# A decoder block on eight cores: norm reciprocals in four parts, and the last two half tiles' roots with columns on partitions

### Which function is being tuned?

```python
def rms_norm(x, g):
    y = x * lax.rsqrt(jnp.mean(x * x, axis=-1, keepdims=True) + EPS)
    return y * g
...
x = x + ga1 * (merged @ w_out[l])
h = rms_norm(x, g_ffn[l]) * (1 + sc2) + sh2
g_part, u_part = jnp.split(h @ w_ffn_in[l], 2, axis=-1)
x = x + ga2 * ((jax.nn.silu(g_part) * u_part) @ w_ffn_out[l])
...
return rms_norm(x, g_final)
```

### What does the change do?

`rstd_of` writes its reciprocal to the PSUM bank in four parts of 128 columns, each with a lower priority than before (a higher number), and the scheduler's cost of the root is 1.3 us higher. For the two half tiles at the end, `rstd_short` replaces it: squares are the stationary operand and a column of ones the moving one, so that the sums come out with tokens on partitions, two columns for 256 tokens; root and reciprocal act on these; the reciprocals are put on diagonals of 128 x 128 blocks, and a matmul with ones spreads them to all partitions. The last three chunks' squares go to that matmul without an addition into `ACC`. A root of one element is placed behind the last SiLU, the last SiLU and product are cut in two halves, and the first half tile's finish is placed between the fifth and sixth chunk of the second one.

```diff
-        def rstd_of(total, n, sd, slack, b, in_psum):
+        def rstd_of(total, n, sd, slack, b):
...
-                 reads=[pv_(b), EPSC.iv()], writes=[d.iv(o, o + n)], cost=act_us(n))
-            P.op("dve", lambda e: e.reciprocal(out=bank(b)[:, 0:n] if in_psum else d[o + n, o + 2 * n], in_=d[o, o + n]),
-                 reads=[d.iv(o, o + n)], writes=[pv_(b)] if in_psum else [d.iv(o + n, o + 2 * n)], cost=0.1 + n * 0.0066)
+                 reads=[pv_(b), EPSC.iv()], writes=[d.iv(o, o + n)], cost=act_us(n) + 1.3)
+            for i in range(0, n, 128):
+                P.op("dve", lambda e, i=i: e.reciprocal(out=bank(b)[:, i:i + 128], in_=d[o + i, o + i + 128]),
+                     reads=[d.iv(o + i, o + i + 128)], writes=[pv_(b)], cost=0.9, prio=P.prio + 8)
+
+        def rstd_short(srcs, n, sd, b, late):
+            nk = n // 128
+            d, o = sd
+            last = len(srcs) - 1
+            for m, (t, a) in enumerate(srcs):
+                P.op("pe", [lambda e, m=m, t=t, a=a, i=i: e.matmul(bank(b)[:, i:i + 1], lhsT=t[a + i * 128, a + (i + 1) * 128],
+                                                                   rhs=ONESF.t[:, 0:1], start=(m == 0 and i == 0),
+                                                                   stop=(m == last and i == nk - 1), skip_group_check=True) for i in range(nk)],
+                     reads=[ONESF.iv(), t.iv(a, a + n)], writes=[pv_(b)], cost=0.25 * nk)
+            P.op("act", lambda e: e.activation(out=d[o, o + nk], in_=bank(b)[:, 0:nk], func=AF.Sqrt, bias=EPSC.t[:], scale=1.0 / D),
...
+            P.op("dve", lambda e: e.reciprocal(out=d[o + 8, o + 8 + nk], in_=d[o, o + nk]),
...
+            P.op("dve", lambda e: e.tensor_tensor(out=d[o + 512, o + 512 + n].rearrange("p (i t) -> p i t", i=nk),
+                                                  in0=IDENT.t[:].rearrange("p (o t) -> p o t", o=1).to_broadcast([128, nk, 128]),
+                                                  in1=d[o + 8, o + 8 + nk].rearrange("p (i o) -> p i o", o=1).to_broadcast([128, nk, 128]),
+                                                  op=ALU.mult),
...
+            P.op("pe", [lambda e: e.matmul(bank(b)[:, 0:n], lhsT=ONESF.t[:], rhs=d[o + 512, o + 512 + n], start=True, stop=True)],
+                 reads=[ONESF.iv(), d.iv(o + 512, o + 512 + n)], writes=[pv_(b)], cost=4 * n / 2400 + 0.1, lat=late)
...
-        def ff_in(j, jl, tt):
+        def ff_in(j, jl, tt, cuts=(0, 512)):
...
+            for c0, c1 in zip(cuts, cuts[1:]):
...
+                P.op("act", lambda e, c0=c0, c1=c1: e.activation(out=SG[o + c0, o + c1], in_=bank(bs[0])[:, c0:c1], func=AF.Silu),
...
+                P.op("dve", lambda e, c0=c0, c1=c1, m0=m0, n=n: e.tensor_tensor(out=MG[m0, m0 + n], in0=bank(bs[1])[:, c0:c1], in1=SG[o + c0, o + c1],
...
-            out_of(3, 3, 0, 256, every, False)
-            out_of(4, 3, 256, 256, every, True)
-            finish_tile(3, 0, 256, 3, (6, 7))
-            finish_tile(3, 256, 256, 4, every)
+            P.op("act", lambda e: e.activation(out=RS[512, 513], in_=EPSC.t[:], func=AF.Sqrt), reads=[EPSC.iv()], writes=[RS.iv(512, 513)],
+                 cost=1.5, after=(P.last["act"],))
+            out_of(3, 3, 0, 256, every, ("pool",) * 6 + ("dve",) * 2)
+            how = ("pool",) * 5 + (None,) * 3
+            out_of(4, 3, 256, 256, every[:5], how)
+            finish_tile(3, 0, 256, 3, (0, 1))
+            more = out_of(4, 3, 256, 256, every[5:], how)
+            finish_tile(3, 256, 256, 4, every, more)
```

More of the change, by code:

```diff
@@ new lines, in rstd_of @@
+            for i in range(0, n, 128):
[11 more added lines that the diff above has]
+            P.op("act", lambda e: e.activation(out=d[o, o + nk], in_=bank(b)[:, 0:nk], func=AF.Sqrt, bias=EPSC.t[:], scale=1.0 / D),
+                 reads=[pv_(b), EPSC.iv()], writes=[d.iv(o, o + nk)], cost=0.3)
+            P.op("dve", lambda e: e.reciprocal(out=d[o + 8, o + 8 + nk], in_=d[o, o + nk]),
+                 reads=[d.iv(o, o + nk)], writes=[d.iv(o + 8, o + 8 + nk)], cost=0.16)
+            P.op("dve", lambda e: e.tensor_tensor(out=d[o + 512, o + 512 + n].rearrange("p (i t) -> p i t", i=nk),
+                                                  in0=IDENT.t[:].rearrange("p (o t) -> p o t", o=1).to_broadcast([128, nk, 128]),
+                                                  in1=d[o + 8, o + 8 + nk].rearrange("p (i o) -> p i o", o=1).to_broadcast([128, nk, 128]),
+                                                  op=ALU.mult),
+                 reads=[IDENT.iv(), d.iv(o + 8, o + 8 + nk)], writes=[d.iv(o + 512, o + 512 + n)], cost=0.1 + n / 900)
+            P.op("pe", [lambda e: e.matmul(bank(b)[:, 0:n], lhsT=ONESF.t[:], rhs=d[o + 512, o + 512 + n], start=True, stop=True)],
+                 reads=[ONESF.iv(), d.iv(o + 512, o + 512 + n)], writes=[pv_(b)], cost=4 * n / 2400 + 0.1, lat=late)
@@ L900, in square_add @@
                  reads=[X.iv(a0, a1)], writes=[SQ.iv(o, o + n)], cost=act_us(n, 0))
+            if addeng is None:
+                return (SQ, o)
             P.op(addeng, lambda e: e.tensor_tensor(out=ACC[acc, acc + n], in0=ACC[acc, acc + n], in1=SQ[o, o + n], op=ALU.add),
@@ L922, in second_norm @@
             sb = 6 + tt % 2
-            rstd_of((ACC, (tt % 2) * 512), 512, (RS, ro), 1.5, sb, True)
+            rstd_of((ACC, (tt % 2) * 512), 512, (RS, ro), 1.5, sb)
             P.prio = pos[0] + (16 if tt in (1, 2) else 9)
@@ L971, in ff_in @@
             sgn[0] += 1
[L972 to L976, removed]
+            for c0, c1 in zip(cuts, cuts[1:]):
+                n = c1 - c0
+                m0 = jl * 2048 + tt * 512 + c0
+                P.op("act", lambda e, c0=c0, c1=c1: e.activation(out=SG[o + c0, o + c1], in_=bank(bs[0])[:, c0:c1], func=AF.Silu),
+                     reads=[pv_(bs[0])], writes=[SG.iv(o + c0, o + c1)], cost=act_us(n, 0))
+                P.op("dve", lambda e, c0=c0, c1=c1, m0=m0, n=n: e.tensor_tensor(out=MG[m0, m0 + n], in0=bank(bs[1])[:, c0:c1], in1=SG[o + c0, o + c1],
+                                                                               op=ALU.mult),
+                     reads=[pv_(bs[1]), SG.iv(o + c0, o + c1)], writes=[MG.iv(m0, m0 + n)], cost=dve_us(n, 1, True))
         def ff_out(nj, tt, co, lo, n):
@@ L991, in build_program, with finish_tile @@
         outs = []
-        def finish_tile(tt, lo, n, i, on_dve=()):
+        def finish_tile(tt, lo, n, i, on_dve=(), more=()):
             ro = (i % 2) * 1024
@@ L996, in finish_tile @@
             sb = 6 + i % 2
-            on_bank = len(on_dve) == 8 or n == 512
-            rstd_of((ACC, (i % 2) * 512), n, (RS, ro), 1.5 if n == 512 else 0.0, sb, on_bank)
+            if n == 512:
+                rstd_of((ACC, (i % 2) * 512), n, (RS, ro), 1.5, sb)
+            else:
+                rstd_short([(ACC, (i % 2) * 512)] + list(more), n, (RS, ro), sb, 0.0 if len(on_dve) == 8 else 1.5)
+            if n < 512 and len(on_dve) < 8:
+                P.op("act", lambda e: e.activation(out=RS[ro + 768, ro + 768 + n], in_=bank(sb)[:, 0:n], func=AF.Copy),
+                     reads=[pv_(sb)], writes=[RS.iv(ro + 768, ro + 768 + n)], cost=act_us(n))
             P.prio = pos[0] + (14 if n == 512 else 1)
@@ L1001, in finish_tile @@
                 a0, a1 = xi(tt, co, lo, n)
-                rs = bank(sb)[:, 0:n] if on_bank else RS[ro + n, ro + 2 * n]
-                io = dict(reads=[X.iv(a0, a1), pv_(sb) if on_bank else RS.iv(ro + n, ro + 2 * n), cst_iv], writes=[X.iv(a0, a1)])
+                rs = bank(sb)[:, 0:n]
+                io = dict(reads=[X.iv(a0, a1), pv_(sb), cst_iv] + ([RS.iv(ro + 768, ro + 768 + n)] if n < 512 and len(on_dve) < 8 else []),
+                          writes=[X.iv(a0, a1)])
                 if n == 512 or co in on_dve:
                     P.op("dve", lambda e, co=co, a0=a0, a1=a1: e.scalar_tensor_tensor(
-                            out=X[a0, a1], in0=X[a0, a1], scalar=cst(O_GFIN + co), in1=rs, op0=ALU.mult, op1=ALU.mult), cost=dve_us(n), **io)
+                            out=X[a0, a1], in0=X[a0, a1], scalar=cst(O_GFIN + co), in1=rs, op0=ALU.mult, op1=ALU.mult), cost=dve_us(n, 1, True), **io)
                 else:
@@ L1009, in finish_tile @@
                          reads=[X.iv(a0, a1), cst_iv], writes=[X.iv(a0, a1)], cost=act_us(n), prio=P.prio - 8)
-                    P.op("pool", lambda e, a0=a0, a1=a1: e.tensor_tensor(out=X[a0, a1], in0=X[a0, a1], in1=rs, op=ALU.mult),
-                         cost=pool_us(n), **io)
+                    P.op("pool", lambda e, a0=a0, a1=a1: e.tensor_tensor(out=X[a0, a1], in0=X[a0, a1], in1=RS[ro + 768, ro + 768 + n], op=ALU.mult),
+                         reads=[X.iv(a0, a1), RS.iv(ro + 768, ro + 768 + n)], writes=[X.iv(a0, a1)], cost=pool_us(n))
                 if co % 2 == 1:
@@ L1050, in build_program, with out_of @@
                 load_fo(jl, j)
-            def out_of(i, tt, lo, n, cos, end):
+            def out_of(i, tt, lo, n, cos, ends=("pool",) * 8):
```

(18 more changed lines are left out.)

### Where does the old version spend its time?

How to read it: one execution, slowest core, us unless ns; L and a number is a source line. 1 busy time by engine, 2 the same in 40 slices (tenths; PEclk the granted TensorE clock), 3 DMA queues, 4 the chain that set the end, 5 groups by cost and what they waited for, 6 DMA issues and landing times.

```text
span 1037.1 us, 15487 instructions; the slowest of 8 cores (1030.9 to 1037.1 us)
## 1 busy us (share of the span) xinstructions
PE 969.0 (93%) x5578; PEld 451.0 (43%) x5578; DVE 578.2 (56%) x823; ACT 387.7 (37%) x596; POOL 208.1 (20%) x282
## 2 busy tenths in 40 slices
PE   0599999999999999999989999999999999999993
PEld 0454444444444444444434444444444444444443
DVE  0447868685869786868876512244212243253656
ACT  3466545454545454545357611100111100234233
POOL 3000213132121211113554210000100001113213
PEclk9999999999999999999989999999999999999997
DMA  9970563665362533123702352200522203020222
GB/s 205 192 206 1 82 103 40 105 104 82 53 130 86 122 115 48 22 41 51 123 10 32 51 82 41 40 1 1 92 41 41 41 1 57 15 82 1 82 82 82
DMA packets 44650, 72.25 MB, mean 70 GB/s; under 512 B 19600, under 2 KB 21904, under 8 KB 42528
## 3 DMA queue, kind: packets, MB, share of 16 engines
q0 software_dynamic: 21600, 45.36, 27.7%
q1 hardware_dynamic: 22976, 25.91, 8.0%
HBM read 108.15 MB, written 8.45 MB: 112 GB/s over the span
## 4 chain that ended last, share of the span: by engine, by line
PE 80%; DVE 8%; DMA 4%; issue 3%; ACT 3%; POOL 1%; DVEq 0%; ACTq 0%; POOLq 0%
PE psum L967 29%; PE psum L586 27%; PE psum L980 14%; PE psum L909 5%; DMA wadaB<-w_ada_l 4%; DVE rden L763 3%; PE psum L738 3%; PE psum L714 1%; DVE cv L661 1%; DVE nrm L764 1%; DVE pT L726 1%; PE psum L469 1%; DVE cv L669 1%; DVE nrm L766 0%; DVE u L649 0%
## 5 line engine op out<-in xcount | busy, mean ns | idle before, releaser
L586 PE MATMUL psum<-h,ws 128*128 128x512 bf16 (+1 forms) x1744 | 370.0, 364 | 5.1 <-ACT kT L597 1.4
L967 PE MATMUL psum<-h,fws 128*128 128x512 bf16 x1408 | 307.1, 380 | 0.0
L586 PEld LDWEIGHTS psum<-h,ws 128*128 128x128 bf16 x1744 | 160.1, 98 | 182.0 <-issue 29.5
L967 PEld LDWEIGHTS psum<-h,fws 128*128 128x128 bf16 x1408 | 138.1, 98 | 169.1 <-issue 5.1
L975 DVE TENSOR_TENSOR mg<-psum,sg 128x512 bf16<-128x512 f32 x88 | 60.7, 690 | 198.6 <-PE psum L967 193.7
L972 ACT ACTIVATE sg<-psum 128x512 bf16<-128x512 f32 x88 | 52.4, 596 | 308.6 <-PE psum L967 300.0
L980 PE MATMUL psum<-mg,fwo 128*128 128x512 bf16 (+1 forms) x760 | 153.1, 363 | 1.0 <-DVE mg L975 1.0
L763 DVE RECIPROCAL rden<-rden 128x256 f32<-128x256 f32 x64 | 111.9, 1749 | 12.0 <-ACT rden L761 11.3
L987 DVE SCALAR_TENSOR_TENSOR xres<-psum,modc,xres 128x512 f32<-128x512 f32 (+1 forms) x104 | 73.8, 710 | 78.2 <-PE psum L980 78.2
L777 POOL TENSOR_TENSOR mg<-nrm,cv 128x256 bf16<-128x256 f32 x64 | 53.7, 840 | 296.6 <-DVE nrm L766 154.1
L980 PEld LDWEIGHTS psum<-mg,fwo 128*128 128x128 bf16 x760 | 74.3, 98 | 79.2 <-issue 1.5
(11 more groups left out here) (92 smaller groups left out, 708.1 us busy)
## 6 DMA issues: line engine op xcount, KB each, us to landing
ws<-w_in_l POOLq DMA_DIRECT2D x50, 256.0 KB, 5.3
fws<-w_fi_l POOLq DMA_DIRECT2D x44, 256.0 KB, 4.7
wadaB<-w_ada_l POOLq DMA_DIRECT2D x20, 512.0 KB, 6.8
xres<-xtok SPq DMA_DIRECT2D x8, 1024.0 KB, 10.3
xres<-xt SPq DMA_DIRECT2D x8, 1024.0 KB, 6.4
out<-xres SPq DMA_DIRECT2D x12, 512.0 KB, 2.7
fwo<-w_fo_l POOLq DMA_DIRECT2D x22, 256.0 KB, 6.4
wadaA<-w_ada_l POOLq DMA_DIRECT2D x4, 512.0 KB, 23.5
```

The lines of the kernel that those rows point to most:

```text
L586: P.op("pe", [lambda e, k=k: e.matmul(bank(b)[:, 0:n], lhsT=WS[s * 1024 + k * 128, s * 1024 + (k + 1) * 128], rhs=hk(k, col, n), start=(k ...
L967: P.op("pe", [lambda e, k=k, w=w, wo=wo, b=b: e.matmul(bank(b), lhsT=w[wo + k * 128, wo + (k + 1) * 128], rhs=hk(k, 128 + tt * 512, 512), ...
```

### What were the times without the change?

| | |
|---|---|
| time, median of 3 runs | 1039.27 us (1039.09 to 1039.4) |
| the profiled execution's own time | 1038.8 us |
| its span, slowest core (core 4) | 1037.1 us |
| spans of the eight cores | 1030.9 to 1037.1 us |
| TensorE matmul (PE) busy | 969.0 us, 93% |
| VectorE (DVE), ScalarE (ACT), GpSimd (POOL) busy | 56%, 37%, 20% |
| reciprocals of 512 columns in `rstd_of` (L474) | 7, of 3.36 us each |
| idle TensorE ahead of the output projection (L909) | 4.1 us in all |
| idle TensorE ahead of the last down projection (L980) | 1.0 us |

### Faster or slower?

Run time went down by 0.59%.

The changed kernel takes 1032.01 us (1031.58 to 1032.74, four runs) against 1039.18 us (1037.09 to 1039.4) for the kernel before; the ratio is 0.9941, with a 95% interval of 0.9929 to 0.9953. That is about 6.1 us by the ratio and 7.2 us by the medians. The profiled execution took 1032.74 us, with a span of 1031.0 us on its slowest core. Seven of the executions in this document had one die's four cores at a granted clock of 0.81 to 0.95 and took 1098 to 1217 us; every time given here leaves them out.

The account below looks back on a forecast made before the run. The prediction took TensorE as the bound where the change acts, and a VectorE, ScalarE and TensorE chain behind its last matmul; 2.4 + 0.2 + 2.1 = 4.7 us saved gave 1034.6 us, between 1032.2 and 1037.4.

Parts of the forecast that it names:

- The sum: Whole kernel: 2.4 us from the middle, 0.2 from the SiLU, 2.1 from the end, 4.7 us saved, so 1034.6 us.
- the wait of TensorE: Middle: evictions come late behind a 3.36 us reciprocal, TensorE waits 3.02 us for a free bank; 2.4 us taken as saved.
- in four parts an eviction waits for one part at most: Middle: with the reciprocal in parts of about 0.84 us ranked behind evictions, an eviction waits for one at most; 2.4 us saved.
- the chain to the final VectorE products: End: from the last matmul to the final eight VectorE products, 5.7 to 7.4 us instead of 8.7; 2.1 us taken as saved.
- one column sum: End: one of ten new small matmuls with squares as weights, priced at 0.3 to 0.45 us, an estimate.
- root, reciprocal and diagonal: End, in the chain behind the last matmul: these steps together priced at about 1.15 us.
- the last broadcast: End, in the chain before the final VectorE products: priced at 0.65 to 1.2 us.
- The halves of the last SiLU: Before the last output matmuls: the SiLU in halves lets them start about 0.2 us earlier.
- The other side: Small matmuls cost 0.9 us, all ten on the chain, middle's wait stays: 1041 us; chance of slower by over 0.2% 0.05.

### Why was the prediction right in direction and nearly in size, and where its paths were wrong?

**The sum.** 1034.6 us was forecast, 4.7 us faster. On cores whose clock stayed up the change gained 4.6 us from the first output-projection matmul to the end (544.4 to 539.8 us). The measured median, 1032.01 us, is 0.2 us below the low end of the range of 1032.2 to 1037.4; the ratio to the kernel before, 0.9941, makes 1033.1 us of the 1039.27 that the forecast started from, and that is inside. What is missing, 1.4 us by the ratio and 2.5 by the medians, has its cause, as far as the profiled executions show it, in one term that the sum left out: the two slowest cores before had lost a further 2.9 us to the clock. Some of that did not arrive, because in the profiled executions the slowest core after the change happened to begin its output projection 1.4 us later.

**The main cause: the wait of TensorE, and what the clock did behind it.** Before, a reciprocal of 3.36 us stood ahead of the evictions, and TensorE waited 3.02 us for a bank on every core. The change cut that to 0.3 us: 2.7 us on each core, where 2.4 were forecast. On two of the eight cores the granted clock also fell from 2.4 to 1.2 GHz during the wait, and the next 56 matmuls cost them 2.9 us more; those were the two slowest cores, and the metric is the slowest core. With only the reciprocal's part of the change the wait fell to 0.3 us, no core lost clock, and the kernel took 0.9961 of the time before. With everything but that part, the wait was back, four of eight cores lost clock, and the ratio was 0.999. The forecast quoted the row of the eight matmuls behind the wait with its 3.57 us for its wait alone, and did not ask why eight matmuls, which take 1.89 us on the next core, took 3.57.

The Trainium skill ("TensorE: Matmul & The Clock Gate", Part 1) says that the clock is set by how busy the array has been recently, and that the moment at which it changes varies from run to run. The traces agree, between cores of one execution: waits of the same 3.02 us left 1.00 on core 3 and 0.50 on core 4.

**A step that failed in the middle: "in four parts an eviction waits for one part at most".** No eviction went between the parts of the second tile's reciprocal, the one that TensorE had waited behind; the parts ran back to back in 4.15 us, 0.8 us longer than one piece. With the parts at the old rank the wait was 3.8 us, longer than before, all eight cores lost clock, and the ratio was 0.9995. With one piece at the lower rank the wait was gone, and the kernel took 1030.49 us, 0.9941 of the time before. What helped is the order: seven evictions ahead of the reciprocal. The forecast had named the lower rank too, but took its 2.4 us from the length of a part; that it came near the 2.7 measured is luck.

**A step that failed at the end: that the chain to the final VectorE products ends the kernel.** The forecast added up the time from the end of the matmul stream to those products, 5.7 to 7.4 us for 8.7, and took 2.1 us as saved. Its terms held: the stretch measured 6.1 us, one column sum, priced at 0.3 to 0.45 us, cost 0.29 to 0.35, root, reciprocal and diagonal took 1.06 us for the 1.15 forecast, and the last broadcast 1.19 us, the upper end of its 0.65 to 1.2, with the granted clock at 0.50 by then. But the path is another one. The span ends 8.3 us behind GpSimd's last product for the first half tile, on all eight cores before and after, and SyncE is done with the last store 2.7 us before the end. The final VectorE products can move without the end: after the change the last broadcast took 0.67 to 0.75 us on five cores and 1.19 on three, and the stretch from the last matmul's start to the end is 15.8 to 15.9 us on all eight. What gave the 2.0 us measured is that GpSimd's products end 7.3 us behind the matmul stream, not 9.2: the first half tile's reciprocal, on two columns and with the table load out of its way, comes sooner. Putting only the table load forward gave 0.9 us, and the rest of the end's change 1.1 us more. So 2.1 us forecast against 2.0 measured is a right size for the wrong path: the forecast's own chain gained 2.6 us, and it does not set the end.

This path still has slack that the change left. The first half's diagonal was ready at 1015.33 us, but the matmul stream ended at 1015.39, and the first half's broadcast stood in TensorE's order behind eight matmuls of the second half's sums and began at 1017.01. Up to 1.6 us could lie there, an estimate from the last two times; no run tried it.

The table load itself is 1.28 us in this trace. The Trainium skill ("ScalarE: Activation LUTs", What ACT_TABLE_LOAD costs) gives 1,283 ns for it, with which the row agrees.

**The halves of the last SiLU.** 0.2 us was forecast; TensorE's wait there fell from 1.01 to 0.75 us. It does not show in the stage, 349.2 us against 349.1, since 0.5 us of column sums now lie inside it.

**The other side.** The forecast's way to a slower kernel was small matmuls of 0.9 us, all ten on the chain, and a wait that stayed. None came about: they cost a third of that, eight of the ten stood behind the stream, and the wait fell to 0.3 us.

### What carries over to other kernels?

A long operation that nothing needs soon should be ranked behind the evictions that free the matmul's banks; cutting it into parts without ranking it lower only added the parts' overhead here, and left the wait. The simplest form, one whole reciprocal at the lower rank, was also the best: 539.3 us from the output projection to the end, against 539.8 with the parts.

When a wait of TensorE is priced, read also the durations of the matmuls behind it, on several cores: if equal matmuls are slower there, the wait costs more than its idle time, and since the slowest core sets the time, a loss on one core of eight is enough. A change that shortens every core can be hidden in the time for as long as such a loss remains elsewhere; stages between instructions of the same core show it.

Before a tail is priced, look for what the last instruction of the span waits for, and for the distance to the end that stays the same on every core. Here it was GpSimd's last product, and not the chain that looked longest.

### What did the hardware show that was not expected?

The same wait of 3.0 us halved the clock on two of eight cores in one execution and on four of eight in another, and cost those cores 1.7 to 2.9 us each. In that second kernel one core waited only 2.5 us and kept its clock. At 3.8 us all eight lost clock, and in the five kernels whose waits there were at most 0.6 us none of the 40 cores did. What decides between cores at 3.0 us is open; no run here tells it.

In all eight kernels traced, on all 64 cores, GpSimd's closing DRAIN ended 8.09 us after its last product, and the span 0.23 us later, while SyncE's DRAIN had been over for 1.7 to 3.2 us.

A reciprocal of 512 columns takes 3.36 us in one piece and 4.15 us in four; on two columns it takes 0.17.
